# Cache copies, embedding rows by channel, and four smaller moves in a hybrid decoder step

### What is the reference?

```python
h = rms_norm(x, ln1)
rq, rk, rv, rg, aq, ak, av, gr, ga = split(h @ w_in)
ret_out = readout(retention(rotary(rq), rotary(rk), rv), rg)   # 8 heads, chunks of 128; samples: one step
att_out = sum over g of alpha[g] * dilated_attention(aq, ak, av, g)   # windows 128, 512, 2048
mixed = sigmoid(gr) * (ret_out @ w_rb) + sigmoid(ga) * (att_out @ w_ab)
x = x + mixed @ w_o
u = rms_norm(x, ln2) @ w_u
x = x + square(relu(u)) @ w_d
x = x + sigmoid(x @ w_pg) * (ple @ w_pl)        # the embedding rows ple: 256 channels a token
y = rms_norm(x, lnf_g)
# also returned: the retention states, and the K/V caches moved on by one row
```

### What does the change do?

Six moves: (1) the embedding rows come from the host by channel, in one load, and are no longer turned on TensorE and copied by ScalarE; with that ScalarE's cache copies stand right behind a pass's ReLUs; (2) in the attention loop the value products of a step stand at the head of the next step; (3) for the sample chunk two state updates each move behind a product; (4) the last chunk's gated output is turned after branch block 3 and not 1; (5) the last two normed tiles are turned together, ahead of up block 4; (6) the first tile of x is the first load, the second half of the first value weights waits for it, and the norm's gain is loaded from ScalarE's queue.

```diff
-    pp = din("pp", [S, 256])
-    psm = din("psm", [4, 256])
+    pp = din("pp", [128, 2 * NT])
...
         for s in range(NIT):
+            h, x_ = value_step(s - 1)
+            if h is not None:
+                pe_values(h, x_)
             h, x_ = value_step(s)
             if h is not None and x_ < 16:
                 pe_turn(h, x_)
...
-            if h is not None:
-                pe_values(h, x_)
             for it in EXTRA[s]:
                 pe_project(it)
...
+            if c is not None and c != 16:
+                pe_ret_scores(c, i)
+            if n is not None:
+                pe_ret_gemm(n, 3)
             if c == 16:
                 pe_new_update(0, i)
                 pe_new_update(1, i)
             elif c is not None:
-                pe_ret_scores(c, i)
+                pe_ret_update(c, i)
             if n is not None:
-                pe_ret_gemm(n, 3)
+                pe_ret_gemm(n, 4)
             if c == 16:
                 pe_new_update(2, i)
                 pe_new_update(3, i)
-            elif c is not None:
-                pe_ret_update(c, i)
-            if n is not None:
-                pe_ret_gemm(n, 4)
...
-                if f == 0 and bi == 1:
+                if f == 0 and bi == 3:
                     pe_ret_back(15, NCH - 1)
...
-                    if j == 0 and fi == 0 and bi in (2, 3):
-                        turn_h(13 + bi)
+                    if j == 0 and fi == 0 and bi == 4:
+                        turn_h(15)
+                        turn_h(16)
...
-            for t in PLE_AT.get(j, ()):
-                rows = rows_of(t)
-                b = 4 + nd % 4
-                nd += 1
-                claim(b, ("pT2", t))
-                pe.wait_ge(*at("pp", t))
-                for c in range(2):
-                    ins = T.transpose(out=bankbf(b)[:, 128 * c:128 * c + rows], in_=pin[t % 4][0:rows, 128 * c:128 * (c + 1)],
-                                      identity=identb[0:rows, 0:rows])
-                bank_of["ple", t] = b
-                ins.then_inc(*pe_dn("ple", t))
...
-                    pe.wait_ge(*at("pT2", u))
+                    pe.wait_ge(*at("pp"))
...
-            for t in PLE_AT.get(j, ()):
-                rows = rows_of(t)
-                act.wait_ge(*at("ple", t))
-                A.copy(out=pT2[:, :, 128 * t:128 * t + rows],
-                       in_=bankbf(bank_of["ple", t])[:, 0:256].rearrange("p (c n) -> p c n", c=2)[:, :, 0:rows]).then_inc(*act_ev("pT2", t))
             if j:
                 copy_caches(7)
...
         for f in range(2):
+            if f:
+                pool.wait_ge(*at("x", 0))
             G.dma_start(out=wv0[:, :, f, :], in_=w_v[0, :, 2048 * f:2048 * (f + 1)].rearrange("p (k n) -> p k n", k=8)).then_inc(
...
+            if j == 2:
+                G.dma_start(out=pT2, in_=pp[:, :].rearrange("p (c n) -> p c n", c=2)).then_inc(*pp_in("pp", by=16))
...
+        load_x(0)
         Y.dma_start(out=cf, in_=cf_d[:, :]).then_inc(*c_cf("cf", by=16))
-        Y.dma_start(out=grow, in_=ln1g[0:1, 0:512]).then_inc(*c_gt("gr", by=16))
-        Y.dma_start(out=grow2, in_=ln1g[0:1, 512:1024]).then_inc(*c_gt("gr", by=16))
-        load_x(0)
```

More of the change, by code:

```diff
@@ L361, in build_once @@
     LAG = 7
-    NIT = NU + LAG + 17
+    NIT = NU + LAG + 18
     def tiles(u):
@@ L524, in build_once @@
     wpl = view("wpl", OP + 8256, 2048, BF16).rearrange("p (k n) -> p k n", k=2)
-    pin = views("pp", OP + 12352, 256, BF16, 4)
-    pp_in = sigs("pp_in", 4)
+    pp_in = board.line("pp_in")
     c_wpl = board.line("c_wpl")
@@ L533, in dn_w @@
         return wm[(2 * j + 1) % 6].rearrange("p (k n) -> p k n", k=4)
-    PLE_AT = {}
-    for j in range(1, 7):
-        PLE_AT[j] = range(3 * (j - 1), min(3 * j, 17))
     x2b = views("x2b", ORT[0], 1024, BF16, 2)
@@ L1149, in tables @@
             A.copy(out=gcol, in_=ps[:, bank_of["gc", ], 0:8]).then_inc(*act_ev("gc"))
+        A.dma_start(out=grow, in_=ln1g[0:1, 0:512]).then_inc(*c_gt("gr", by=16))
+        A.dma_start(out=grow2, in_=ln1g[0:1, 512:1024]).then_inc(*c_gt("gr", by=16))
         for i in range(2):
@@ L1248, in act_program @@
                 turned_h(t - 2)
-        turned_h(15)
-        turned_h(16)
         nu = 0
@@ L1254, in act_program @@
                 for bi, (t0, w) in enumerate(NBLK):
+                    if j == 0 and fi == 0 and bi == 4:
+                        turned_h(15)
+                        turned_h(16)
                     act.wait_ge(*at("up", j, fi, bi))
@@ L2177, in make_in_maps @@
             m["cv%d" % g] = f(caches_v[g][0, 4 * c:4 * c + 4]).reshape(4, w, 512)
-        m["pp"] = f(inp["p_prompt"][0, c])
-        m["psm"] = f(inp["p_sample"][0, 4 * c:4 * c + 4, 0])
+        p = np.concatenate([f(inp["p_prompt"][0, c]), f(inp["p_sample"][0, 4 * c:4 * c + 4, 0])], 0)
+        m["pp"] = f(p.T.reshape(2, 128, NT).transpose(1, 0, 2).reshape(128, 2 * NT))
         maps.append(m)
```

### What does the profiler show before the change?

The page is one execution under the profiler, slowest core; times in us unless marked ns, Lnnn a source line. Parts: engine busy times, 40 slices in busy tenths (PEclk is TensorE's granted clock), DMA queues, the critical chain, the costliest instruction groups (busy, mean ns, idle before and its releaser), DMA issues.

```text
span 1599.6 us, 26533 instructions; the slowest of 8 cores (1577.9 to 1599.6 us)
## 1 busy us (share of the span) xinstructions
PE 1458.6 (91%) x8921; PEld 777.9 (49%) x8921; DVE 830.8 (52%) x1549; ACT 601.0 (38%) x1322; POOL 273.4 (17%) x332
## 2 busy tenths in 40 slices
PE   5999988989569987998999989999999999999997
PEld 3445545555345543444555544554444444444443
DVE  2134437777543554554443436545646646646776
ACT  5555445555104544666222215431121120120564
POOL 2110004233351433444000001100000000000111
PEclk9999998999758998998999999999999999999999
DMA  9452242331462214112712034544998887972112
GB/s 222 113 109 84 90 86 48 66 67 38 94 116 76 74 49 102 34 35 52 154 40 41 1 75 136 106 73 69 155 168 157 171 139 146 203 140 84 53 80 80
DMA packets 62379, 152.91 MB, mean 96 GB/s; under 512 B 14432, under 2 KB 38121, under 8 KB 57256
## 3 DMA queue, kind: packets, MB, share of 16 engines
q0 software_dynamic: 10544, 43.52, 17.9%
q1 hardware_dynamic: 50168, 63.71, 14.0%
q10 hardware_dynamic: 1536, 43.99, 12.8%
HBM read 173.70 MB, written 65.01 MB: 149 GB/s over the span
## 4 chain that ended last, share of the span: by engine, by line
PE 75%; DVE 6%; issue 5%; DMA 4%; ACT 4%; ACTq 2%; SPq 2%; POOL 1%; DVEq 0%; POOLq 0%
PE psum L289 67%; ACTq L266 2%; PE psum L689 1%; DVE sc L1368 1%; SPq L1916 1%; DVE smq L1438 1%; DMA xr<-x 1%; DMA xt<-x 1%; DVE stat L1377 1%; ACT x2T L1285 1%; ACT pr L1123 1%; DMA lscr<-stT 1%; PE psum L658 1%; PE psum L816 1%; DMA ml<-lscr 1%
## 5 line engine op out<-in xcount | busy, mean ns | idle before, releaser
L289 PE MATMUL psum<-h2T,wm 128*128 128x411 bf16 (+1 forms) x1280 | 230.5, 342 | 14.4 <-DVE rT L1625 14.0
L289 PE MATMUL psum<-wm,rT 128*128 128x512 bf16 (+1 forms) x1088 | 240.8, 380 | 0.1
L1616 DVE TENSOR_TENSOR xb<-psum,xb 128x512 f32<-128x512 f32 (+1 forms) x272 | 186.0, 690 | 44.5 <-DVE xb L1616 29.7
L289 PE MATMUL psum<-wr,hT 128*128 128x512 bf16 x768 | 191.4, 398 | 0.5 <-DVE rt L1682 0.5
L289 PEld LDWEIGHTS psum<-h2T,wm 128*128 128x128 bf16 x1280 | 125.0, 98 | 117.1 <-issue 22.8
L1625 DVE TENSOR_TENSOR rT<-psum,rl 128x411 bf16<-128x411 f32 (+1 forms) x160 | 91.8, 585 | 156.5 <-ACT rl L1259 156.5
L289 PEld LDWEIGHTS psum<-wm,rT 128*128 128x128 bf16 (+1 forms) x1088 | 104.5, 97 | 127.2 <-issue 4.9
L289 PE MATMUL psum<-hT,wqk 128*128 128x512 bf16 x640 | 155.1, 388 | 3.0 <-ACT q0T L1091 2.6
L1259 ACT ACTIVATE rl<-psum 128x411 f32<-128x411 f32 (+1 forms) x160 | 79.9, 514 | 160.6 <-PE psum L289 147.9
L289 PE MATMUL psum<-hT,t1w 128*128 128x411 bf16 (+1 forms) x640 | 120.5, 342 | 0.0
L289 PEld LDWEIGHTS psum<-wr,hT 128*128 128x128 bf16 x768 | 73.8, 102 | 82.5 <-issue 14.0
(11 more groups left out here) (216 smaller groups left out, 2019.7 us busy)
## 6 DMA issues: line engine op xcount, KB each, us to landing
ks<-ck ACTq DMA_DIRECT2D x16, 1023.5 KB, 34.6
vs<-cv ACTq DMA_DIRECT2D x16, 1023.5 KB, 29.8
wm<-w_up POOLq DMA_DIRECT2D x8, 1024.0 KB, 38.2
wm<-w_dn POOLq DMA_DIRECT2D x8, 1024.0 KB, 34.2
y<-xb SPq DMA_DIRECT2D x16, 512.0 KB, 2.7
kt<-rk SPq DMA_DIRECT2D x17, 432.0 KB, 3.4
xr<-x SPq DMA_DIRECT2D x14, 512.0 KB, 3.7
wr<-w_ret POOLq DMA_DIRECT2D x6, 1024.0 KB, 16.7
```

The source lines that it names most:

```text
L289: ins = T.matmul(out, lhsT=l, rhs=r, start=(i == 0), stop=(i == n - 1))
L1616: V.tensor_tensor(out=xv, in0=ps[0:rows, bank_of["dn", j, t, hf], :], in1=xv, op=ALU.add).then_inc(*dve_dn("dadd", j, t, hf))
```

### How long did it take before?

| | |
|---|---|
| time, median of 3 | 1603.13 us (1601.12 to 1603.74) |
| profiled execution, its own time | 1600.66 us |
| its span, slowest core (fastest core) | 1599.6 us (1577.9 us) |
| TensorE busy | 1458.6 us, 91% |
| VectorE, ScalarE, GpSimd busy | 830.8, 601.0, 273.4 us |
| chain of waits: share of TensorE | 75% |
| DMA moved | 152.91 MB, mean 96 GB/s |

### Faster or slower?

Faster: a run takes 1.6% less time than it did.

The kernel took 1576.07 us (median of 4, 1573.58 to 1581.32) against 1602.12 us before on the same chip: a ratio of 0.9841, 95% interval 0.9814 to 0.9869, 25.5 us less with 21.0 to 29.8 us as its bounds. The profiled execution's spans by core are 1564.9 to 1575.0 us; before they were 1577.9 to 1599.6 us. Before, four cores took 1577.9 to 1581.9 us and the other four 1595.8 to 1599.6 us; after, seven of the eight lie between 1571.7 and 1575.0 us. The slowest core gained 24.6 us, and the cores came closer together. Executions in which some cores ran at a clearly lower granted clock throughout are left out of every ratio here, which leaves two each for the changed kernels of experiments 1 and 3.

The account below looks back on a forecast made before the run. TensorE was taken to bound the MLP except once after each of passes 1 to 6. Savings of 17 us there, 2, 2.5, 1.5 and 0 elsewhere, sum 23: 1603 - 23 = 1580 us, 8 in 10 between 1570 and 1593.

Parts of the forecast that it names:

- the other moves: Start, attention, retention and tail: the five moves besides the embedding rows and cache copies were to save 6 us.
- The main mechanism: MLP, after passes 1 to 6: ScalarE issues copies only after the turned rows, delaying the next ReLUs; 2.8 us lost each.
- the MLP's term: Between MLP passes: 8.5 us breaks, 5.8 us filled by four up blocks, 2.8 us lost; six times, 17 us saved.
- The first tile of x first: Kernel start: the tile lands some 8 us sooner, but half the value weights wait for it; 2 us saved.
- Values a step behind: Attention: reaches only the few waits on turned probabilities, of 24.2 us, with other products in the step; 1.5 us saved.
- The sample chunk's updates behind a product: Retention: a product fills TensorE's 4.6 us wait for masked keys; the new rows' output comes some 2.5 us sooner.
- the two late turns: The last chunk's output and the last normed tiles, turned later, meet no wait: 0 us.
- The way to the other side: MLP: earlier copies crowd weight loads, TensorE waits 5 us in each of six passes, 30 us: 1610 us; slower given 0.04.

Follow-up runs that it names:

- experiments 1 and 3: 1: kernel before with embedding rows by channel, copies right behind the ReLUs, 0.9862; 3: kernel before with cache copies issued ahead of copying the turned rows, 0.9889.

### Why the forecast of 1580 us held, and where its parts did not

The kernel went from 1602.1 us to 1576.1 us, a ratio of 0.9841 (0.9814 to 0.9869). The forecast was 1580 us, 23 us less, made of 17 us from the MLP and 6 us from the other moves. The main mechanism was right. The 17 us were too few and the 6 us too many, and the two misses partly cancel: that the time came within 4 us of the forecast is in part luck.

**The main cause, as forecast.** Between two passes of the MLP the time hung on ScalarE's program order. It waited for the turned embedding rows, which TensorE makes behind the last down product, then issued seven cache copies in 6.5 us, and only then came the next pass's first ReLU. TensorE had four PSUM banks' worth of up blocks to do in that time and then stood still. The change puts the seven issues under the down products. With the copies issued ahead of the embedding rows and nothing else changed, the kernel took 0.9889 of its time before (0.9851 to 0.9928), though the rows were still turned. With nothing turned, but the copies held back to the end of the down products, it took 0.9939 (0.9919 to 0.9960), which by the ratios is 15.7 us above the changed kernel. From the MLP's first up product to its last the slowest core took 425.0 us before, 404.6 us with the copies ahead and the rows still turned, and 401.6 us with the rows by channel and the copies ahead but none of the other five moves. So the place of the issues cost some 20 us, and the turning some 3 us, 0.5 us a pass.

**The size of the MLP's term: 17 us forecast, 22.7 us measured.** The forecast took each break on TensorE for 8.5 us, let four up blocks of 1.44 us run in it and called the rest, 2.8 us, lost. The breaks before were 8.3 to 8.9 us long, 51.4 us in six. The forecast's block of 1.44 us was the mean over all blocks, slowed ones among them. At full clock it is 1.39 us: a stretch of 36 blocks and 34 down products took 79.76 us, one of 16 blocks and 34 down products 51.89 us. The 24 blocks done in the breaks then take 33.4 us, which leaves 18.0 us lost. What the forecast left out is what the standstills did to the clock. Two of the stretches between breaks took 53.45 and 53.57 us where others took 51.89 us, and the last, with 8 products more, 55.42 us: some 5 us in all. The granted clock is 0.97 in these three and 1.00 in the others. With the breaks gone these 5 us went too. Together that is 23 us; from the first up product to the last the MLP's time fell from 425.0 to 402.4 us on the slowest core of each run, 22.7 us. The four faster cores of the kernel before lost only 7 to 8 us there (409.7 to 410.6 us).

**The other five moves: 6 us forecast, 2.2 us measured** (from 5.1 us less to 0.8 us more), with those five alone. The step that failed is the first load: it was to gain 2 us and costs some 3 us. Three profiled kernels lack the five moves (the one before, one with the first move alone, one with only the copies put ahead of the embedding rows) and three have them (the one after, one with these five alone, and the one after with its copies held back). The stretches that are compared below are means over the eight cores, from one execution of each.

- *The first tile of x first: 2 us forecast, some 3 us lost.* It began with the name of a row: the load that lands at 18.2 us was taken for the first tile of x; it is the third. Ahead of its first value product TensorE turns three tiles, and the third is the last to land. The queue's timeline before (start, us, what) shows the three loads:

```profile
2.13 0.36 SPq L1969 DMA_DIRECT2D xt<-x  x1
...
3.01 0.43 SPq L1969 DMA_DIRECT2D xt<-x  x1
...
5.60 1.37 SPq L1969 DMA_DIRECT2D xt<-x  x2
```

  The piece of the chain of waits that ends with that load, at 18.2 us, starts at 5.60 us: the third. With the change the first tile's square starts at 9.0 us and not 12.2 us, the third tile still lands at 18.20 us, and the first value product starts at 23.16 us against 23.52 us. So nothing is gained there, and the fifth tile now comes late. ScalarE squares it without a wait before, and waits 3.66 us for its load after (start, us, engine, what, in brackets the wait):

```profile
24.52 1.06 ACT L1133 ACTIVATE jk<-xu 128x1024 bf16<-128x1024 f32 x1
...
27.98 1.06 ACT L1118 ACTIVATE jk<-xu 128x1024 bf16<-128x1024 f32 x1 [3.66 <-DMA xu<-x]
```

  ScalarE waits for these later tiles on 23 of the 24 cores with the five moves and on none of the 24 without. The first query and key product starts at 46.7 to 47.8 us with them and at 44.5 to 44.9 us without. Of the five moves only this one acts so early; why the load lands later was not tried.

- *Values a step behind: 1.5 us forecast.* TensorE's waits for turned probabilities fell from 29.7 us (24.2 and 5.5 us, two groups) to 25.6 us (22.1 and 3.5 us), more than forecast. But its wait for the merged softmax weights grew, from 3.3 to 6.3 us over the cores to 4.1 to 12.7 us, so some of the time saved may have been given back there; no run separates the two. From the first query and key product to the first retention product it takes 367.8 to 370.9 us with the five moves and 371.5 to 372.0 us without: 1 to 4 us less, a part of which may be the late start made good.

- *The sample chunk's updates behind a product: 2.5 us forecast, about that gained.* The wait for the masked keys fell from 4.6 to 2.8 us, 1.8 us, since the product put in it takes only 1.8 us. The later wait of 10.0 us for a gated output, which hangs on a store of the states, stayed 10.0 us. From the first retention product to the first gate product of the branches it takes 321.7 to 323.0 us with the five moves and 325.6 to 325.7 us without, some 3 us less.

Of the two late turns, which were forecast to meet no wait and bring nothing, that of the last normed tiles met one: TensorE now waits 1.1 us for ScalarE's copy of them, ahead of the MLP's up blocks, where no such wait stood before. The MLP, from its first up product to its last, takes 402.4 us on every core with it and 401.6 us on every core with the first move alone, 0.8 us more. The late turn of the last chunk's output can't be told from nothing. None of the five was run by itself; the stretches show where the time went, and that the 2.2 us are what is left of a loss and gains.

**The way to the other side did not come about.** The copies begun a down phase sooner were to crowd the weight loads. The DMA engines are indeed as good as full between 1100 and 1400 us, shares of 0.96 to 1.03 on the slowest core, and the up weights take a median of 45.2 us to land, not 38.2 us. Yet TensorE waits for no weights there: each load is issued at least 83 us before its first product, and a pass takes 57 us.

### What carries over to other kernels?

An engine that computes little can still stand on the critical path by the order of its program: look at what it must wait for before it issues a DMA, and at what stands behind the issue. Issues that nobody waits for belong where that engine has idle time, here under the down products. When a chain is followed back to a load, count the loads on the queue's timeline before naming it: the one that lands last, not the first of its kind, sets the start. And when a load is moved forward, look at what lands later for it: here a tile that had been in time was waited for.

### What did the runs show of the hardware?

**Issuing a copy is not free, and not equally dear on all cores.** Seven HBM-to-HBM copies held ScalarE's queue 6.5 us, mostly 0.6 to 1.0 us each, but one took 2.07 us on core 6. Under the Trainium skill's "DMA: Bandwidth & Descriptors", section "Issuing engines are not separate DMA queues", the time on the sequencer to initiate a DMA is usually small beside the DMA itself. That is so here too (a median of 34.6 and 29.8 us to land for the two kinds of copy); it was the place in the program that made it cost.

**One core of each neighbouring pair got off lightly.** TensorE's wait for squared ReLUs in the MLP before, core 0 and then core 1:

```profile
PE psum L289 <- DVE rT L1625: 4.5, 6, 1.8
```

```profile
PE psum L289 <- DVE rT L1625: 12.0, 6, 2.4
```

Cores 0, 2, 4 and 7 waited 3.9 to 4.9 us, cores 1, 3, 5 and 6 12.0 to 15.0 us; after pass 1 the third copy's issue took 0.99 us on core 0 and 2.04 us on core 1. In each pair the core that came first to the end of the first down phase (1097.09 against 1100.69 us for cores 0 and 1) was the light one. With the five other moves alone the light cores were 0, 3, 4 and 6, and with nothing turned but the copies held back 1, 2, 4 and 7; there too they were the first of each pair. So it is not a matter of the core's number. The Trainium skill's "Trainium Architecture — The Big Picture", section "The hierarchy (trn2)", has two neighbouring cores share one HBM stack. The pattern by pairs agrees with that; no run here shows what it is that they share. Since the time is the slowest core's, the heavy half set it.

**Short standstills of TensorE cost more than their length, on some occasions.** Windows of 2 us before, on core 6 (busy times, granted clock, DMA share, GB/s), around a wait of 2.7 us:

```profile
1168.00:1170.00 2.00, 0.96 (x6) 0.31 (x4) 0.00 (x0) 0.00 (x0) 0.00 (x0) 1.00 0.75 135
1170.00:1172.00 2.00, 0.37 (x2) 0.21 (x3) 1.10 (x3) 1.72 (x4) 0.00 (x0) 0.86 0.33 66
1172.00:1174.00 2.00, 2.00 (x8) 0.84 (x7) 0.96 (x2) 0.01 (x1) 0.00 (x0) 0.50 0.42 41
1174.00:1176.00 2.00, 2.00 (x11) 1.02 (x10) 0.58 (x1) 0.51 (x1) 0.00 (x0) 0.79 1.44 209
1176.00:1178.00 2.00, 2.00 (x13) 1.14 (x12) 0.59 (x1) 0.83 (x2) 0.00 (x0) 1.00 1.93 373
```

After the standstill the clock is granted at half, 1.2 of 2.4 GHz, and is at 1.00 again from 1176 us on; that stretch of the MLP took 53.45 us instead of 51.89 us. Not every wait of that length does it: after one of 2.6 us, a pass later, the clock stayed at 1.00 and the stretch took 51.89 us. The four cores of this run whose waits stayed at 1.8 us or less showed no fall in the MLP.
